# Rows normalised ahead go through DRAM and a transposing load to VectorE instead of TensorE and ScalarE; one descriptor run per weight load and a new order in tile 0

**Profile.** The page is one execution under the profiler, slowest core; times in us unless marked ns, Lnnn a source line. Parts: engine busy times, 40 slices in busy tenths (PEclk is TensorE's granted clock), DMA queues, the critical chain, the costliest instruction groups (busy, mean ns, idle before and its releaser), DMA issues.

```text
span 1684.4 us, 24494 instructions; the slowest of 8 cores (1668.5 to 1684.4 us)
## 1 busy us (share of the span) xinstructions
PE 1594.7 (95%) x8528; PEld 731.8 (43%) x8528; DVE 1236.9 (73%) x1765; ACT 857.3 (51%) x1581; POOL 534.0 (32%) x757
## 2 busy tenths in 40 slices
PE   1768999999999999998999999999999999999997
PEld 1324444444444444443344444444444444444443
DVE  2143786868686876788969779698697796986986
ACT  2236637272828282724627537447265385373560
POOL 4042332323233323422304405224134053152340
PEclk9789999999999999999999999999999999999999
DMA  9995765857575857987532222112222222222101
GB/s 161 168 188 123 193 144 128 169 130 180 119 180 114 188 115 174 204 216 172 179 84 76 75 88 88 39 75 88 63 77 83 70 71 64 88 88 63 63 1 63
DMA packets 114874, 196.07 MB, mean 116 GB/s; under 512 B 39920, under 2 KB 74992, under 8 KB 113648
## 3 DMA queue, kind: packets, MB, share of 16 engines
q1 hardware_dynamic: 90256, 151.77, 30.9%
q0 software_dynamic: 19888, 38.54, 15.4%
q10 hardware_dynamic: 4608, 4.20, 0.8%
HBM read 180.53 MB, written 56.13 MB: 141 GB/s over the span
## 4 chain that ended last, share of the span: by engine, by line
PE 83%; DMA 7%; DVE 6%; ACT 1%; issue 1%; POOL 1%; SPq 1%; DVEq 0%; ACTq 0%; POOLq 0%
PE ps L710 32%; PE ps L564 21%; PE ps L724 18%; PE ps L626 5%; DMA sb_win<-win 4%; PE ps L603 3%; PE ps L575 3%; PE ps L552 1%; DVE sb_xr L996 1%; DMA sb_xr<-x 1%; DVE sb_sc L1198 1%; DVE sb_st L971 1%; DMA glu<-sb_glu 1%; DVE sb_yg L1198 1%; PE ps L612 1%
## 5 line engine op out<-in xcount | busy, mean ns | idle before, releaser
L710 PE MATMUL ps<-sb_hT,sb_wup 128*128 128x512 bf16 x2816 | 615.5, 381 | 11.6 <-DVE sb_sc L1198 10.7
L710 PEld LDWEIGHTS ps<-sb_hT,sb_wup 128*128 128x128 bf16 x2816 | 276.3, 98 | 349.3 <-DVE sb_sc L1198 13.6
L564 PE MATMUL ps<-sb_hT,sb_win 128*128 128x512 bf16 x1792 | 402.3, 383 | 19.6 <-DMA sb_win<-win 15.2
L724 PE MATMUL ps<-sb_wdn,sb_gT 128*128 128x512 bf16 x1408 | 305.4, 379 | 0.5 <-POOL sb_gT L1376 0.5
L564 PEld LDWEIGHTS ps<-sb_hT,sb_win 128*128 128x128 bf16 x1792 | 176.5, 99 | 236.4 <-issue 24.5
L1376 POOL TENSOR_TENSOR sb_gT<-sb_yg,sb_sc 128x512 bf16<-128x512 f32 x176 | 224.9, 1279 | 82.9 <-ACT sb_yg L934 81.6
L724 PEld LDWEIGHTS ps<-sb_wdn,sb_gT 128*128 128x128 bf16 x1408 | 137.6, 98 | 167.0 <-issue 1.0
L948 ACT ACTIVATE sb_yg<-ps,sb_cols 128x512 f32<-128x512 f32 x176 | 138.0, 784 | 67.0 <-PE ps L710 66.7
L1365 POOL TENSOR_TENSOR sb_mg<-sb_sc 128x512 bf16<-128x512 f32 x64 | 105.6, 1652 | 165.7 <-DVE sb_sc L1047 165.6
L948 ACT ACTIVATE sb_sc<-ps,sb_cols 128x512 f32<-128x512 f32 x176 | 136.3, 775 | 41.3 <-PE ps L710 34.2
L934 ACT ACTIVATE sb_yg<-sb_yg 128x512 f32<-128x512 f32 x176 | 111.3, 632 | 77.2 <-POOL sb_yg L1385 39.4
(11 more groups left out here) (109 smaller groups left out, 1560.1 us busy)
## 6 DMA issues: line engine op xcount, KB each, us to landing
sb_xr<-x SPq DMA_DIRECT2D x64, 512.0 KB, 5.9
sb_xs<-x SPq DMA_DIRECT2D x60, 512.0 KB, 4.2
sb_taps<-glu SPq DMA_DIRECT2D x128, 135.0 KB, 5.5
x<-sb_xr SPq DMA_DIRECT2D x32, 512.0 KB, 3.9
out<-sb_xs SPq DMA_DIRECT2D x31, 512.0 KB, 2.6
wsc<-wff POOLq DMA_DIRECT2D x21, 512.0 KB, 6.6
sb_win<-win POOLq DMA_DIRECT2D x28, 256.0 KB, 38.3
sb_wup<-wsc SPq DMA_DIRECT2D x14, 512.0 KB, 10.4
```

Source lines behind the costliest of these rows:

```text
L564: mm = e.matmul(ps[:, b, :], lhsT=win[:, k, kc, :], rhs=hT[it % 2][:, kc, :], start=(kc == 0), stop=(kc == KC - 1))
L710: mm = e.matmul(ps[:, b, :], lhsT=wup[n][:, w, kc, :], rhs=hT[0][:, kc, :], start=(kc == 0), stop=(kc == KC - 1))
L724: mm = e.matmul(ps[:, b, :], lhsT=gT[:, n, s * P:(s + 1) * P], rhs=wdn[:, n, h * 512:(h + 1) * 512], start=(n == 0), stop=(n == NFF - 1))
```

**Timings so far.**

| what | value |
|---|---|
| time of the profiled execution, span of its slowest core | 1685.99 us, 1684.4 us |
| busy share of TensorE, VectorE, ScalarE, GpSimd | 95%, 73%, 51%, 32% |
| TensorE busy, 0 to 50 us, 98 to 150 us | 7.23 us of 50, 35.89 us of 52 |
| TensorE and VectorE busy, 324 to 404 us (one tile) | 80.00 us and 59.12 us of 80 |
| TensorE idle for DMA in the first tile: w_ada, w_in, taps | 40.7 us, 15.2 us, 7.2 us |
| queue of GpSimd over the whole span: packets, MB, share of 16 engines | 19888, 38.54, 15.4% |
| row loads (sb_xr<-x) over the whole span, issue to landing | 5.9 us (median of 64) |
| transposing loads of the MLP half: one issue on SyncE, issue to landing | 1231 ns, 3.6 us (medians) |
| modulating one 128x512 block on ScalarE | 794 ns (median) |

**Computes.**

```python
mod = silu(c) @ w_ada + b_ada
sh1, sc1, g1, sh2, sc2, g2 = split(mod, 6)

h = layer_norm(x) * (1 + sc1) + sh1
a_val, a_gate, u_pool, gate_a, gate_b = split(h @ w_in)      # 512, 512, 512, 1024, 1024 columns
ya = causal_dwconv(a_val * sigmoid(a_gate), w_dw_a, b_dw_a)  # width 31
ya = silu(layer_norm(ya, ln_a_g, ln_a_b)) @ w_pw_a
yb = (causal_pool(u_pool) @ w_pool) * pool_scale             # windows 2, 4, 8, 16
mix = (sigmoid(gate_a) * ya + sigmoid(gate_b) * yb) @ w_out
x = layer_norm(ALPHA * x + g1 * mix, ln1_g, ln1_b)

h = layer_norm(x) * (1 + sc2) + sh2
v, gt = split(causal_dwconv(h @ w_up, w_dw_f, b_dw_f))       # width 3, 2816 columns each
x = layer_norm(ALPHA * x + g2 * ((gelu(gt) * v) @ w_down), ln2_g, ln2_b)
```

**Modification.** From tile 2 on (and for the first MLP tile) the normalised rows xb are stored to DRAM, loaded back into hT by eight transposing loads, and scaled and shifted in place by VectorE after the sixth branch product. TensorE's transposes and ScalarE's modulation stay for tiles 0 and 1 alone. On SyncE the store and the loads stand before and behind the row loads for the output projection. Weight loads are one issue instead of two halves. In the first tile GpSimd waits for the first rows of x before its weights; the rest of the weights are issued together; the row loads of tile 1 wait for the second gate block, and the statistics, normalisation and transposes of tile 1 come some blocks later.

```diff
 # SyncE, per tile
             if it == 0:
+                e.wait_ge(*t_g.at(0, 3))
                 for s in range(NSUB):
                     load_front(1, s)
-                e.wait_ge(*t_g.at(0, 3))
+                e.wait_ge(*a_xn.at(1, 0))
                 e.dma_start(out=g1b[:, :], in_=brow_d.broadcast_to([P, D])).then_inc(q_brow.sem, 16)
...
             if it > 0:
+                e.wait_ge(*a_xn.at(it + 1, 3))
+                if it > 1:
+                    e.wait_ge(q_ht.sem, 16 * KC * (it - 1))
+                e.dma_start(out=xn_d.rearrange("(s p) d -> p s d", p=P), in_=xb[:, :, :]).then_inc(q_xn.sem, 16)
                 for s in range(NSUB):
                     load_res(it - 1, s)
+                e.wait_ge(q_xn.sem, 16 * it)
+                e.wait_ge(*t_g.at(it - 1, 15))
+                for kc in range(KC):
+                    e.dma_start(out=hT[(it + 1) % 2][:, kc, :], in_=xn_d[:, kc * P:(kc + 1) * P], transpose=True).then_inc(
+                        q_ht.sem, 16)
 # TensorE
-                    e.wait_ge(*a_ht.at(it, kc))
+                    e.wait_ge(*(a_ht.at(it, kc) if it < 2 else v_ht.at(it - 2, kc)))
...
             else:
-                transposes(it + 1)
                 mix_out(it - 1, 0)
                 mix_out(it - 1, 1)
...
             branches(it, 5)
+            gate(it, 7)
             if it == 0:
                 transposes(1)
-            gate(it, 7)
 # ScalarE
-            else:
-                modulate(it + 1)
...
             for j in range(3, KC):
                 gates(it, j)
-                if it == 0 and j == 3:
-                    for h in range(2):
-                        rstd0(1, h)
-                if it == 0 and j == 4:
-                    for s in range(NSUB):
+                if it == 0 and j in (4, 5):
+                    for s in (2 * j - 8, 2 * j - 7):
                         normalise(1, s)
-                if it == 0 and j == 6:
+                if it == 0 and j in (3, 4):
+                    rstd0(1, j - 3)
+                if it == 0 and j == 7:
                     modulate(1)
-                if it == 0 and j == 7:
-                    rstd0(2, 0)
 # VectorE
+        def modulate_rows(it):
+            p = 1 if it < nt else 4
+            for kc in range(KC):
+                if kc == 0:
+                    e.wait_ge(q_ht.sem, 16 * KC * (it - 1))
+                e.tensor_scalar(out=hT[it % 2][:, kc, :], in0=hT[it % 2][:, kc, :], scalar1=modcols[:, p, kc:kc + 1],
+                                scalar2=modcols[:, p - 1, kc:kc + 1], op0=ALU.mult, op1=ALU.add).then_inc(v_ht.sem, 1)
...
             for j in range(KC):
                 gate_products(it, j)
-                if it == 0 and j < 2:
-                    front_stats(1, 2 * j)
-                    front_stats(1, 2 * j + 1)
+                if it == 0 and j in (2, 3):
+                    front_stats(1, 2 * j - 4)
+                    front_stats(1, 2 * j - 3)
...
+                if it > 0 and j == 5:
+                    modulate_rows(it + 1)
 # GpSimd
         def load_in(m):
-            load_halves(win[:, 2 * m:2 * m + 2, :, :], win_d[:, 2 * m * D:(2 * m + 2) * D], q_win[m])
+            e.dma_start(out=win[:, 2 * m:2 * m + 2, :, :].rearrange("p n k c -> p (n k c)"),
+                        in_=win_d[:, 2 * m * D:(2 * m + 2) * D]).then_inc(q_win[m].sem, 16)
...
+        e.wait_ge(q_xr[0].sem, 16)
         for h in range(2):
             load_ada(0, h, ada_a)
...
-                    load_halves(wpw[:, :, :].rearrange("p c (k d) -> p c k d", d=P), wpw_d, q_wpw)
+                    load_in(8)
+                    e.dma_start(out=wpw[:, :, :].rearrange("p c d -> p (c d)"), in_=wpw_d).then_inc(q_wpw.sem, 16)
                     e.dma_start(out=wpool[:, :], in_=wpool_d).then_inc(q_wpool.sem, 16)
-                    load_in(8)
-                if it == 0 and g == 2:
-                    for m in (9, 10, 11):
+                    for m in range(9, 14):
                         load_in(m)
-                if it == 0 and g == 3:
-                    for m in (12, 13):
-                        load_in(m)
```

More of the change, by code:

```diff
@@ L83, in build_nc @@
     h2_d = dmid("h2", [S, D], BF16)
+    xn_d = dmid("xn", [T, D], BF16)
     glu_d = dmid("glu", [4 * P, PAD + S], BF16)
@@ L185, in build_nc @@
     q_cols, q_ident, q_ln1, q_ln2 = sig("q_cols", 16), sig("q_ident", 16), sig("q_ln1", 32), sig("q_ln2", 32)
-    q_ada = [[sig("q_ada%d_%d" % (p, h), 32) for h in range(2 if p < 2 else 1)] for p in range(3)]
+    q_ada = [[sig("q_ada%d_%d" % (p, h), 16) for h in range(2 if p < 2 else 1)] for p in range(3)]
     q_rg = sig("q_rg", 16)
-    q_win = [sig("q_win%d" % m, 32) for m in range(14)]
-    q_wpw, q_wpool = sig("q_wpw", 32), sig("q_wpool", 16)
+    q_win = [sig("q_win%d" % m, 16) for m in range(14)]
+    q_wpw, q_wpool = sig("q_wpw", 16), sig("q_wpool", 16)
     q_cast = sig("q_cast", 16)
@@ L200, in build_nc @@
     q_dn = [sig("q_dn%d" % i, 16) for i in range(len(DN_PARTS))]
+    q_xn, q_ht = sig("q_xn", 16), sig("q_ht", 16 * KC)
     q_hl = sig("q_hl", 16 * KC)
@@ L224, in build_nc @@
     v_dm, v_dr, v_lnf, v_apf = sig("v_dm", 8), sig("v_dr", 8), sig("v_lnf", 12), sig("v_apf", 8)
-    v_end = sig("v_end", 4)
+    v_end, v_ht = sig("v_end", 4), sig("v_ht", 8)
     p_set, p_head, p_win, p_fix = sig("p_set", 3), sig("p_head", 1), sig("p_win", 10), sig("p_fix", 8)
@@ L517, in mod_half @@
         def mod_half(p, h, stage, b):
-            e.wait_ge(q_ada[p][h].sem, 32)
+            e.wait_ge(q_ada[p][h].sem, 16)
             for n in range(4):
@@ L524, in mod_rows @@
         def mod_rows(p, stage, pair):
-            e.wait_ge(q_ada[p][0].sem, 32)
+            e.wait_ge(q_ada[p][0].sem, 16)
             e.wait_ge(*v_rep.at(0, 0))
@@ L593, in gate @@
                 if it == 0:
-                    e.wait_ge(q_win[6 + j].sem, 32)
+                    e.wait_ge(q_win[6 + j].sem, 16)
                 proj(it, 12 + 2 * j + w, pair[w]).then_inc(t_g.sem, 1)
@@ L643, in tensor_program @@
                 if it == 0:
-                    e.wait_ge(q_win[c].sem, 32)
+                    e.wait_ge(q_win[c].sem, 16)
                 proj(it, 2 * c, pair[0], first=(c == 0)).then_inc(t_a1.sem, 1)
@@ L652, in tensor_program @@
                 if it == 0:
-                    e.wait_ge(q_win[4 + g // 2].sem, 32)
+                    e.wait_ge(q_win[4 + g // 2].sem, 16)
                 proj(it, 8 + g, pool_bank[g]).then_inc(t_p.sem, 1)
@@ L675, in tensor_program @@
             if it == 0:
-                e.wait_ge(q_wpw.sem, 32)
+                e.wait_ge(q_wpw.sem, 16)
                 e.wait_ge(q_wpool.sem, 16)
@@ L708, in tensor_program @@
                         if n == 0 and w == 0:
-                            e.wait_ge(*(a_ht.at(nt, kc) if it == 0 else a_mod.at(it - 1, kc)))
+                            e.wait_ge(*(v_ht.at(nt - 2, kc) if it == 0 else a_mod.at(it - 1, kc)))
                         mm = e.matmul(ps[:, b, :], lhsT=wup[n][:, w, kc, :], rhs=hT[0][:, kc, :],
@@ L773, in normalise @@
                 e.wait_ge(*t_rg.at(it - 3, 0))
+                e.wait_ge(q_xn.sem, 16 * (it - 2))
             e.activation(out=xb[:, s, :], in_=rows_ahead(it, s)[:, :], func=AF.Identity, scale=rs0[:, s:s + 1],
@@ L780, in normalise_first @@
                 e.wait_ge(*t_rg.at(5, 0))
+                e.wait_ge(q_xn.sem, 16 * (nt - 2))
             e.wait_ge(*slot_here(s, k_front(nt)))
@@ L796, in modulate @@
         def modulate(it):
-            p = 1 if it < nt else 4
             for kc in range(KC):
@@ L802, in modulate @@
                 e.activation(out=hT[it % 2][:, kc, :], in_=ps[:, banks_tr[q], :].bitcast(BF16)[:, a * T:(a + 1) * T],
-                             func=AF.Identity, scale=modcols[:, p, kc:kc + 1], bias=modcols[:, p - 1, kc:kc + 1])._wait_ge(
+                             func=AF.Identity, scale=modcols[:, 1, kc:kc + 1], bias=modcols[:, 0, kc:kc + 1])._wait_ge(
                     *t_tr.at(it, q)).then_inc(a_ht.sem, 1)
@@ L865, in scalar_program @@
                     store_glu(it, c - 1)
+                if it == 1 and c == 0:
+                    rstd0(2, 0)
                 if it == 1 and c > 0 and c < 3:
@@ L1157, in vector_program @@
                     v_z.sem, 1)
+            if it == 0:
+                pool_out(it, 2)
             e.wait_ge(*a_ms.at(it, 2))
@@ L1166, in vector_program @@
                 mix_norm(it - 1, 3)
-            if it == 0:
-                pool_out(it, 2)
             for j in range(KC):
                 gate_products(it, j)
-                if it == 0 and j < 2:
-                    front_stats(1, 2 * j)
-                    front_stats(1, 2 * j + 1)
-                if it == 0 and j == 1:
+                if it == 0 and j == 0:
                     pool_out(it, 3)
[L1176 to L1180, removed]
+                if it == 0 and j in (3, 4):
+                    shift0(1, j - 3)
+                if it == 0 and j in (2, 3):
```

(28 more changed lines are left out.)

**Outcome.** The edit cost 0.67% of the run time.

The changed kernel takes 1697.79 us (median) against 1688.91 us in the same comparison: ratio 1.0067, 95% interval 1.0036 to 1.0099, so 8.9 us slower by the medians. The forecast was 1671 us, with a range of 1661 to 1682 us. All ratios leave out executions in which the cores of one die ran at a clearly lower granted clock.

A forecast was written before the change was run, and what follows sets the result against it. TensorE was taken to bind steady mixing tiles (80.00 us of 80 busy) and DMA the first tile; 12.6 - 3 + 3 + 8 - 4 = 16.6 us of gain gave 1671 us, range 1661 to 1682 us.

The forecast's parts named there:

- 3 + 8 - 4 = 7 us: Start: 3 us from the weight queue, 8 us off the third gate weights' wait, 4 us lost to tile 1's late modulations.
- 12.6 - 3 = 9.6 us: Mixing tiles: 12.6 us from transposes leaving TensorE in seven tiles, less 3 us for output projection row loads behind the store.
- The transposes off TensorE, 7 x 1.8 = 12.6 us: Seven tiles: TensorE is always busy in a steady tile, so removing 1.80 us of transposes shortens each; 12.6 us in all.
- the store and eight loads at 1.2 us an issue and 3.6 us to landing should end near 375 us: Steady tile: rows normalised by 353 us return in time for VectorE's modulation, between 398.4 and 403.5 us.
- I take off 3 us in all for this: Output projection: its row loads, needed at 361.7 us amid unbroken VectorE work, stand behind the store; 3 us lost.
- The price of a weight byte on the queue: Start: 0.117 ns of engine time falls towards 0.102 with longer runs; 4 us before the first projection, less 1 for x.
- the 4 us taken off for late modulations at the end of tile 0: End of first tile: tile 1's later transposes leave ScalarE's eight modulations bare, costing some 4 us.
- The way to the other side: Seven tiles: late transposed rows stop VectorE amid the branches and TensorE by 4 us each, giving 1699 us; slower 0.07.

The follow-up runs named there:

- Lighter weight loads in tile 7: Changed kernel, but GpSimd's eight loads of up weights in tile 7 read rows already bf16 instead of f32: 1691.29 us, ratio 0.9978.

**Why the prediction was wrong.**

Some words first. The route is the new way of the normalised rows: a store to DRAM and eight transposing loads for each tile of 512 rows. It takes TensorE's transposes out of tiles 1 to 7 of the mixing half, and it runs in the same tiles. The up stage is the product with w_up in the first MLP tile, behind tile 7. Taps are the shifted copies that the convolution waits for.

The main cause: the eight transposing loads of a tile need DMA time, and the forecast had priced them by their issue and by a landing time from the MLP half, where the DMA engines were mostly idle (share 0.21 in 850 to 1650 us). At the two ends of the mixing half they collide with transfers that VectorE, and TensorE behind it, needs. The kernel became 8.9 us slower (ratio to before 1.0067). The new start by itself, without the route, has a ratio of 0.9965, a gain of about 6 us where 3 + 8 - 4 = 7 us were forecast. So the route, forecast as a gain of 12.6 - 3 = 9.6 us, cost about 17 us (1.0067 less 0.9965). Keeping the route for tiles 3 to 7 alone brings the ratio to 0.9928, and loading the same bytes untransposed brings it to 0.9914.

- **The transposes off TensorE, 7 x 1.8 = 12.6 us: right in a steady tile, wrong as a product of seven.** A tile without waits fell from 82.22 to 80.44 us, and VectorE's modulation fitted in, at 0.40 us an operation where 0.3 to 0.65 us were assumed. But tiles 2 to 6 together gained 4.7 us instead of 9.0 (8.3 us against the new start alone, whose tiles 2 to 6 were 3.6 us longer than before), tile 7 lost 2.4 us, and tile 1 and the up stage lost far more.
- **"the store and eight loads at 1.2 us an issue and 3.6 us to landing should end near 375 us": the step that failed.** In the MLP half 1.2 us an issue is right, and a landing takes 2.8 us (median over that half; 3.6 us in 760 to 960 us). In the mixing half eight issues held SyncE for 18.8 to 29.7 us in the middle tiles, 26.3 us in tile 1 and 37.4 us in tile 7 on the profiled core (17.1 to 43.2 us in all tiles of the eight cores), against some 10 us by the forecast. During these issues the DMA share was 1.00 to 1.19; during those of the MLP half it was 0.41 to 0.85. The middle tiles could bear it better: their DMA share rose from 0.69 to 0.95, and what stood behind the issues was less urgent. Untransposed, the same loads held SyncE for 4.2 us in tile 1 and 7.6 us in tile 7, and the share of a middle tile was 0.74.
- **"I take off 3 us in all for this": mis-sized by the two ends, which it had not looked at.** In tile 1 (91.4 us before, 101.9 us changed) the gain and bias of the layer norm stood behind the transposing loads; VectorE waited 10.3 us for them and TensorE 4.5 us behind it. Issued ahead of the loads, with all transfers kept, the tile took 95.7 us, as with the new start alone (95.9 us). So 6 us of it are the order in SyncE's queue. In the up stage (99.1 us before, 113.7 us changed) VectorE waited for the residual rows of tile 7, 5.9 to 19.9 us on the eight cores, and the stage grew with this wait (107.4 us with the shortest, 120.9 us with the longest). Issuing these rows from ScalarE's queue did not help (122.0 us, but there they stood behind ScalarE's own waits). Lighter weight loads in tile 7 did (104.2 us, and no gain from them without the route: 99.3 against 99.2 us). This loss is a shortage of DMA time: the 80 us up to the MLP half already had a DMA share of 0.95. What remains with lighter or plain loads (5.1 and 6.6 us) is again rows that come late on some of the cores: with either, cores on which VectorE did not wait for them took 100.5 to 101.2 us. VectorE's added modulation stays in both runs; its part in the last 1 to 2 us was not tested.
- **The clock made the second loss larger.** On the profiled core TensorE waited 20.8 us in that stage, 7.0 us on the same core before, and its matmuls took 100.1 us against 93.0 us before. The mean granted clock was 1.00 ahead of a wait of 7.8 us and 0.61 in the 8 us behind it, so mostly the lower of its two levels (1.2 GHz of 2.4). The forecast had no term for this.
- **The start: near in its net, by terms that were each off.** The price of a weight byte on the queue fell from 0.117 to 0.104 ns of an engine's time (1553 us of engine time for 14.94 MB), as forecast. The first projection came 6.6 us earlier instead of 3, and tile 0 took 7.2 us less instead of 4; the 4 us taken off for late modulations at the end of tile 0 came to under 1 us of waits. But 4.5 us came back in tile 1 and 3.6 us in tiles 2 to 6, where TensorE then waited for the taps; with the start alone the kernel took 1686.58 us, ratio 0.9965. The forecast had not looked past tile 0, so that the net is near is partly luck.
- **The way to the other side was nearly the right time, mostly for another reason.** 1699 us had been named for rows that land late in each of seven tiles, with TensorE stopped for 4 us in each. In the profiled execution VectorE waited for them in 9 of 56 tiles (seven tiles on eight cores), 1.0 to 7.9 us each, and TensorE 3.2 us behind it at most. What cost most was other traffic at two places. So the nearness of the time is luck.

The Trainium skill, in "DMA: Bandwidth & Descriptors", section "Latency and other measured facts", gives 261 GB/s for transposing DMA in one form, about 4 us for the 1.05 MB of a tile (an estimate from that page). No tile of the mixing half here came near it: eight issues alone took 17.1 us or more on every core, and the measurement decides. The same page of the Trainium skill, section "Issuing engines are not separate DMA queues", says that transfers from different issuing engines share the same DMA engines, so that issuing elsewhere saves the issue alone. The run with the rows on ScalarE's queue does not contradict it (up stage 122.0 us against 113.7 us), but ScalarE's own waits keep it from being a test.

**What to carry to other kernels.**

Work taken off a full engine and given to DMA is paid in DMA time: read the DMA share of each stretch where it will run, and price transposing loads from a stretch that is as full. Look at the first and last of a row of like tiles by themselves, and at what stands behind the new issues in the queue; here the five tiles in the middle gained and the two ends lost more. Put small loads that others wait for ahead of a long run of issues, and leave the old way where the DMA engines are already full.

**What was not expected of the hardware.**

- The eight transposing loads of 1.05 MB raised the DMA share of an 80 us tile from 0.74 (plain loads) to 0.95, some 17 us of all 16 engines in that tile. In the last tile of the mixing half the same 4096 packets took 111.5 us of engine time, 7 us of all 16. Packets under 512 B went from 39920 to 70176 in the whole kernel.
- The issue itself stretches: one transposing issue took 1.2 us of SyncE (median) in the MLP half and up to 17.2 us in the mixing half, with a median of 1.5 us.
- VectorE scaled and shifted a 128x512 bf16 block in place in 401 ns (median), half of the 798 ns that ScalarE took to do it out of PSUM.

```profile
L378 SPq DMA_TRANSPOSE sb_hT<-xn x56: 1173/1484/17195, 188.7 to 721.3; - x56
L1051 DVE TENSOR_SCALAR sb_hT<-sb_hT,sb_modcols x56: 398/401/1364, 234.9 to 728.1; 128x512 bf16<-128x512 bf16 x56
L815 ACT ACTIVATE sb_hT<-ps,sb_modcols x16: 768/798/859, 30.1 to 135.2; 128x512 bf16<-128x512 bf16 x16
```
